# Copies of the cache windows issued beneath the second prompt attention and the first feed-forward part, and the final norm's factor applied after the turn into rows

### What does this kernel compute?

```python
def rms_norm(x, g):
    xf = x.astype(jnp.float32)
    y = xf * lax.rsqrt(jnp.mean(xf * xf, axis=-1, keepdims=True) + RMS_EPS)
    return (y * g.astype(jnp.float32)).astype(x.dtype)

def squared_relu_mlp(h, w_up, w_down):
    return jnp.square(jax.nn.relu(h @ w_up)) @ w_down

# per layer:  x = x + mixer(rms_norm(x));  x = x + squared_relu_mlp(rms_norm(x));  at the end y = rms_norm(x)
# each cache window of the sample rows, dilated groups of layer 0 (the window branch of layer 1 alike):
        kv_all = jnp.concatenate([bufs[g], qkv[:, :, g, 1:3]], axis=1)
        keep = min(window, past_len + nt)
        new_bufs.append(kv_all[:, kv_all.shape[1] - keep:])
```

### What does the change do?

Three parts.

1. SP's copies. 20 copies behind block 86 are gone. In the first feed-forward part a copy stands behind every second block instead of every third (16 for 10). 7 copies stand behind the window loads of sample sub-step 2 and 8 behind those of sub-step 3, that is at the start of the second prompt attention. The rest follow block 87 and on as before (25 for 26).
2. The last down product. Its fourth round is written out (`down(3, kg)`), and behind each of its first three blocks PE does `last_rows` for two chunks: sum of squares and the turn into rows, of `hT` = `xT` times gain, not yet scaled. The turned rows stay in PSUM banks 2 to 6.
3. The final factor. PE turns the variance into columns (4 small matmuls), the root, reciprocal and Newton step run on 128 x 3 numbers, and DVE and ACT scale half of the row tiles each while evacuating them. Four stores in place of two, from `area`.

```diff
             shift(t["cache_a_win0"], t["a_win0_sample"], 1, 4064)
             shift(t["cache_b_win"], t["b_win_sample"], 1, 4088)
+            def copies(n):
+
+                for d, s in shifts[:n]:
+                    sp.dma_start(d, s).then_inc(S["copies_done"], 16)
+                del shifts[:n]
+
             def w_block(i):
                 k = [x for x in (B_AIN, B_AOUT, B_UP0, B_DN0, B_BIN, B_BOUT, B_UP1, B_DN1) if x <= i][-1]
                 j = i - k
...
                     freed(sp, i)
                     if i < 4:
                         window_loads(sp, i, p_landed)
+                        copies(7 if i == 2 else 8)
                     else:
                         page_loads(sp, i, range(SP_SEL), p_landed)
                     continue
...
                 if i < B_AOUT:
                     n_copies = 1 if i >= 4 and i % 4 else 0
                 elif B_UP0 <= i < B_BIN:
-                    n_copies = 1 if i % 3 == 0 else 0
+                    n_copies = 1 if i % 2 == 0 else 0
                 else:
-                    n_copies = {B_UP0 - 1: 16, B_UP1 - 1: 20}.get(i, 1 if i >= B_UP1 else 0)
-                for d, s in shifts[:n_copies]:
-                    sp.dma_start(d, s).then_inc(S["copies_done"], 16)
-                del shifts[:n_copies]
-            while shifts:
-                d, s = shifts.pop(0)
-                sp.dma_start(d, s).then_inc(S["copies_done"], 16)
+                    n_copies = {B_UP0 - 1: 16}.get(i, 1 if i >= B_UP1 else 0)
+                copies(n_copies)
+            copies(len(shifts))
             n_shift = 8 * (8 + 2 + 1 + 1)
             sp.wait_ge(S["copies_done"], 16 * n_shift)
...
                 for c in range(2 * n_blk - 2, 2 * n_blk):
                     sumsq(n, c)
+            def last_rows(c):
+
+                sumsq(4, c)
+                pe.wait_ge(S["h_ready"], 4 * DC + c + 1)
+                for rt in range(RT):
+                    pe.transpose(bk[2 + 2 * rt + c // 4][:, c % 4 * P:(c % 4 + 1) * P], hT[:, c, rt * P:(rt + 1) * P], ident[:, :])
+                pe.matmul(bk[6][32 * (c // 4):32 * (c // 4) + NB, c % 4 * P:(c % 4 + 1) * P], hT[:, c, SEQ:R], ident[:, :], start=True, stop=True).then_inc(S["last_turned"], 1)
+
             def mlp(layer, blk_up, e_up, blk_dn, e_dn):
                 pe.wait_ge(S["h_ready"], DC * (2 * layer + 2))
                 with pe.Fori(0, 4) as it:
...
                                                start=(c == 0), stop=(c == DC - 1))
                             mm.then_inc(S["gemm_done"], 1)
                 pe.wait_ge(S["up_ready"], 32 * (layer + 1))
-                with pe.Fori(0, 4) as nb:
+
+                def down(nb, kg):
+
+                    blk = blk_dn + kg
+                    pe.wait_ge(w_landed[blk % NW], nb * 16 + 16 * (blk // NW + 1))
+                    for half in range(2):
+                        if kg == 0:
+                            pe.wait_ge(S["gemm_evac"], nb * 2 + (e_dn + half - 1))
+                        for c in range(DC):
+                            f = kg * DC + c
+                            mm = pe.matmul(bk[half][:, 0:R], wring[:, blk % NW, c, half * P:(half + 1) * P], upT[:, f * R:(f + 1) * R],
+                                           start=(f == 0), stop=(f == FC - 1))
+                        mm.then_inc(S["gemm_done"], 1)
+
+                with pe.Fori(0, 4 - layer) as nb:
                     for kg in range(4):
-                        blk = blk_dn + kg
-                        pe.wait_ge(w_landed[blk % NW], nb * 16 + 16 * (blk // NW + 1))
-                        for half in range(2):
-                            if kg == 0:
-                                pe.wait_ge(S["gemm_evac"], nb * 2 + (e_dn + half - 1))
-                            for c in range(DC):
-                                f = kg * DC + c
-                                mm = pe.matmul(bk[half][:, 0:R], wring[:, blk % NW, c, half * P:(half + 1) * P], upT[:, f * R:(f + 1) * R],
-                                               start=(f == 0), stop=(f == FC - 1))
-                            mm.then_inc(S["gemm_done"], 1)
+                        down(nb, kg)
+                if layer == 1:
+                    for kg in range(4):
+                        down(3, kg)
+                        if kg < 3:
+                            last_rows(2 * kg)
+                            last_rows(2 * kg + 1)
             pe.wait_ge(S["o_evac"], 2 * H)
             pe.wait_ge(S["oa_ready"], 2 * NS)
...
             pe.wait_ge(S["ob_ready"], 2 * NS)
             product(B_BOUT, 4, E_BOUT, oT, 3)
             mlp(1, B_UP1, E_UP1, B_DN1, E_DN1)
-            for c in range(DC):
-                sumsq(4, c)
-            pe.wait_ge(S["h_ready"], 5 * DC)
-            for c in range(DC):
-                rows(84 + c, hT[:, c, :])
+            last_rows(6)
+            last_rows(7)
+            pe.wait_ge(S["var_ready"], 5)
+            for rt in range(RT):
+                pe.matmul(bk[7][:, 320 + rt:321 + rt], rv[:, 0, rt * P:(rt + 1) * P], ident[:, 0:1], start=True, stop=True)
+            for x in range(2):
+                mm = pe.matmul(bk[7][32 * x:32 * x + NB, 322:323], rv[:, 0, SEQ:R], ident[:, 0:1], start=True, stop=True)
+            mm.then_inc(S["col_done"], 1)
         @block.vector
...
             dve.wait_ge(S["gains_turned"], 1)
             dve.tensor_copy(gains[:, :], bk[2][:, 0:40]).then_inc(S["gains_ready"], 1)
-            GAIN = [0, 16, 8, 24]
+            GAIN = [0, 16, 8, 24, 32]
             def gained(n, c):
-                dve.wait_ge(S["gemm_evac"], (E_AIN, E_UP0, E_BIN, E_UP1)[n] - DC + c + 1)
+                dve.wait_ge(S["gemm_evac"], (E_AIN, E_UP0, E_BIN, E_UP1, E_ALL)[n] - DC + c + 1)
                 dve.tensor_scalar(hT[:, c, :], xT[:, c, :], gains[:, GAIN[n] + c:GAIN[n] + c + 1], None, ALU.mult).then_inc(S["h_ready"], 1)
             def norm_var(n):
...
                 for i in range(DC):
                     dve.wait_ge(S["gemm_done"], done_at(blk_dn) + 8 * (i // 2) + 7 + i % 2)
                     dve.tensor_tensor(xT[:, i, :], bk[i % 2][:, 0:R], xT[:, i, :], ALU.add).then_inc(S["gemm_evac"], 1)
-                    if n < 4:
-                        gained(n, i)
+                    gained(n, i)
             add_tiles(B_AOUT, 1)
             mlp(B_UP0, E_UP0, B_DN0, 2)
...
                                     src.rearrange("p j (c e) -> p c j e", e=2)[:, :, :, e]).then_inc(S["ob_ready"], 1)
             add_tiles(B_BOUT, 3)
+            link(dve.memset(cvar, 1.0))
             mlp(B_UP1, E_UP1, B_DN1, 4)
             norm_var(4)
-            norm_rstd(4)
-            for c in range(DC):
-                dve.scalar_tensor_tensor(hT[:, c, :], xT[:, c, :], gains[:, 32 + c:33 + c], y_r, ALU.mult, ALU.mult).then_inc(S["h_ready"], 1)
+            dve.wait_ge(S["col_done"], 1)
+            dve.tensor_copy(cvar[:, 0:2], bk[7][:, 320:322])
+            for x in range(2):
+                ins = dve.tensor_copy(cvar[32 * x:32 * x + NB, 2:3], bk[7][32 * x:32 * x + NB, 322:323])
+            ins.then_inc(S["cvar_ready"], 1)
+            dve.wait_ge(S["std_ready"], 5)
+            link(dve.reciprocal(crs, cstd))
+            link(dve.tensor_tensor(cstd, crs, crs, ALU.mult))
+            link(dve.tensor_tensor(cstd, cstd, cvar, ALU.mult))
+            link(dve.tensor_scalar(cstd, cstd, -0.5, 1.5, ALU.mult, ALU.add))
+            dve.tensor_tensor(crs, crs, cstd, ALU.mult).then_inc(S["col_ready"], 1)
+            dve.wait_ge(S["col_ready"], 1)
+            dve.wait_ge(S["last_turned"], DC)
+            for rt in range(RT):
+                dve.tensor_scalar(y_rows[:, rt, 0:512], bk[2 + 2 * rt][:, :], crs[:, rt:rt + 1], None, ALU.mult).then_inc(S["y_evac_d"], 1)
+            dve.tensor_scalar(y_rows[0:NB, 2, 0:512], bk[6][0:NB, :], crs[0:NB, 2:3], None, ALU.mult).then_inc(S["y_evac_d"], 1)
         @block.scalar
...
             squares_of(3)
             norm(3)
             squares_of(4)
-            norm(4)
-
-            y = wring.rearrange("p i c n -> p (i c n)")[:, 0:3 * D].rearrange("p (t n) -> p t n", t=3)
-            for c in range(DC):
-                r = 84 + c
-                act.wait_ge(S["rows_turned"], r + 1)
-                b = bk[2 + r % 2]
-                nc.scalar.copy(y[:, 0:2, c * P:(c + 1) * P], b[:, 0:SEQ].rearrange("p (t n) -> p t n", t=RT))
-                nc.scalar.copy(y[0:NB, 2, c * P:(c + 1) * P], b[0:NB, SEQ:SEQ + P]).then_inc(S["rows_evac"], 1)
-            act.wait_ge(S["rows_evac"], 92)
-            act.dma_start(t["y_prompt"].rearrange("a (t p) n -> p (a t) n", p=P), y[:, 0:2, :]).then_inc(S["rows_stored"], 16)
-            act.dma_start(t["y_sample"].rearrange("b a n -> (b a) n"), y[0:NB, 2, :]).then_inc(S["rows_stored"], 16)
-            act.wait_ge(S["rows_stored"], 16 * 18)
+            act.wait_ge(S["cvar_ready"], 1)
+            nc.scalar.activation(cstd, cvar, ACT.Sqrt).then_inc(S["std_ready"], 1)
+            act.wait_ge(S["col_ready"], 1)
```

(19 more changed lines are left out.)

### Where does the old version spend its time?

The page is one execution under the profiler, slowest core; times in us unless marked ns, Lnnn a source line. Parts: engine busy times, 40 slices in busy tenths (PEclk is TensorE's granted clock), DMA queues, the critical chain, the costliest instruction groups (busy, mean ns, idle before and its releaser), DMA issues.

```text
span 1786.1 us, 23452 instructions
## 1 busy us (share of the span) xinstructions
PE 1573.9 (88%) x8593; PEld 1276.7 (71%) x8593; DVE 661.4 (37%) x1526; ACT 389.7 (22%) x1179; POOL 203.4 (11%) x301
## 2 busy tenths in 40 slices
PE   6999998999899999999999999999776800889996
PEld 5877787668788888878888878676544600778885
DVE  2256412158823210036767631554655200112001
ACT  1111111133320000026666511453322100000001
POOL 1100000112401000001111100453242000000000
PEclk8899999999999999989999999998899855999998
DMA  5599999999779976687999423201588999999740
GB/s 172 207 354 381 408 383 342 376 366 333 250 142 257 315 253 235 208 137 116 145 139 145 127 76 108 95 1 48 199 300 281 350 329 328 369 373 375 292 141 24
DMA packets 170946, 423.33 MB, mean 237 GB/s; under 512 B 10376, under 2 KB 131536, under 8 KB 168032
## 3 DMA queue, kind: packets, MB, share of 16 engines
q1 hardware_dynamic: 147840, 344.27, 59.2%
q0 software_dynamic: 19312, 67.47, 14.2%
q10 hardware_dynamic: 3696, 10.32, 1.6%
HBM read 413.88 MB, written 192.48 MB: 339 GB/s over the span
## 4 chain that ended last, share of the span: by engine, by line
PE 70%; SPq 12%; DMA 7%; DVE 6%; issue 2%; ACT 1%; POOL 0%; ACTq 0%; DVEq 0%; POOLq 0%
PE bank L621 18%; PE bank L787 13%; SPq L499 10%; PE bank L774 9%; PE bank L703 4%; PE bank L806 2%; PE bank L857 2%; PE bank L854 2%; PE bank L859 2%; DMA a_win_sample<-oT 2%; PE bank L714 2%; PE bank L658 2%; DMA cring<-cache_b_kv 1%; PE bank L751 1%; DMA a_win_sample<-area 1%
## 5 line engine op out<-in xcount | busy, mean ns | idle before, releaser
L621 PE MATMUL bank<-hT,wring 128*128 128x264 f32 (+1 forms) x1488 | 353.7, 393 | 0.5 <-DVE area L1333 0.5
L774 PE MATMUL bank<-hT,wring 128*128 128x264 f32 x1024 | 232.8, 390 | 108.1 <-DMA wring<-mlp_w_up 108.1
L621 PEld LDWEIGHTS bank<-hT,wring 128*128 128x128 f32 (+1 forms) x1488 | 279.1, 192 | 66.8 <-issue 8.2
L774 PEld LDWEIGHTS bank<-hT,wring 128*128 128x128 f32 x1024 | 195.3, 192 | 145.5 <-issue 104.4
L787 PE MATMUL bank<-area,wring 128*128 128x264 f32 x1024 | 228.4, 386 | 2.8 <-DVE area L1285 2.8
L787 PEld LDWEIGHTS bank<-area,wring 128*128 128x128 f32 x1024 | 194.6, 190 | 36.6 <-DVE area L1283 3.6
L1649 ACT ACTIVATE turned<-xT 128x264 f32<-128x264 f32 x40 | 16.9, 423 | 649.9 <-DVE xT L1289 565.1
L1283 DVE SCALAR_TENSOR_TENSOR area<-bank,rv 128x264 f32 x64 | 27.7, 432 | 274.7 <-PE bank L774 274.4
L1289 DVE TENSOR_TENSOR xT<-bank,xT 128x264 f32<-128x264 f32 x16 | 6.9, 432 | 220.3 <-PE bank L787 220.3
L562 POOL TENSOR_SCALAR area<-ident,small 128x128 f32<-128x128 f32 x96 | 56.3, 603 | 179.9 <-DVE small L1366 179.9
L621 PE MATMUL bank<-oT,wring 128*128 128x264 f32 x256 | 61.9, 400 | 0.9 <-DVE oT L1630 0.5
(11 more groups left out here) (311 smaller groups left out, 2319.6 us busy)
## 6 DMA issues: line engine op xcount, KB each, us to landing
a_win_sample<-cache_a_win SPq DMA_DIRECT2D x64, 2047.0 KB, 21.3
wring<-a_w_in SPq DMA_DIRECT2D x36, 1024.0 KB, 13.4
wring<-mlp_w_up SPq DMA_DIRECT2D x32, 1024.0 KB, 13.4
wring<-mlp_w_down SPq DMA_DIRECT2D x32, 1024.0 KB, 5.1
a_win_sample<-cache_a_win SPq DMA_DIRECT2D x16, 2044.0 KB, 20.2
cring<-cache_a_win POOLq DMA_DIRECT2D x24, 1024.0 KB, 11.3
cring<-cache_b_kv POOLq DMA_DIRECT2D x62, 256.0 KB, 6.5
cring<-cache_b_kv SPq DMA_DIRECT2D x50, 256.0 KB, 7.6
```

Of the source, the lines that this page charges most:

```text
L621: mm = pe.matmul(bk[half if bank is None else bank][0:width, 0:R], wring[:, blk % NW, c, half * P:half * P + width], rhs[:, c, :], start=( ...
L774: mm = pe.matmul(bk[half][:, 0:R], wring[:, blk % NW, c, half * P:(half + 1) * P], hT[:, c, :], start=(c == 0), stop=(c == DC - 1))
```

### How fast was the old version?

| what | value |
|---|---|
| median of 3 runs | 1796.68 us (1793.05, 1796.68, 1798.58) |
| the profiled execution | 1787.76 us |
| its span, first to last instruction | 1786.1 us |
| PE busy / weight load busy | 1573.9 us (88%) / 1276.7 us (71%) |
| DVE / ACT / POOL busy | 661.4 / 389.7 / 203.4 us |
| mean granted clock of PE | 0.942 of full speed |
| DMA queue of SP | 344.27 MB |
| HBM read and written | 413.88 MB, 192.48 MB |

### What was expected?

PE idles while an up weight waits behind 20 copies in SP's queue. 1786.1 - 112.9 + 0 + 0 + 3.5 - 3.3 = 1673.4 us span; 1.7 more gives 1675.1, plus 4.5 offset gives 1680; range 1666 to 1700.

### Faster or slower?

Run time went down by 6.6%.

The changed kernel takes 1677.39 us (median of 4 runs, 1676.13 to 1680.73), the kernel before 1797.38 (4 runs, 1793.05 to 1798.58). The ratio of the two is 0.9339, with a 95% interval of 0.9318 to 0.9360. 1680 was predicted. The profiled execution took 1680.73 us, its span is 1679.0.

A forecast was written before the change was run, and what follows sets the result against it.

The forecast's parts named there:

- The hole, -112.9: Second feed-forward part: PE's wait for up weights queued behind 20 copies goes, its up product falling from 228.2 to 115.3 us.
- Second attention, 0: Second prompt attention: 15 copies and the window loads fit SP's empty 111 us and slow nothing, 0 us.
- The upper end, 20: Second prompt attention: at 8.3 us a copy, transfers end 26 us too late, partly hidden, costing 20 us.
- First feed-forward part, +3.5: First up product: extra copies ahead of blocks 46 and 47 make their weights late, +3.5 us, ends 0 and 14.
- So block 46 is late by 1 to 1.5 us: First up product: copies ahead of block 46's weight use up its half us of room, delaying it 1 to 1.5 us.
- The end, -3.3: Kernel's end: 10.2 us less behind the last down product, 6.9 more inside it, net -3.3, ends -8 and +2.
- the first only behind ACT's third scaling: Kernel's end: the first of four store issues, 0.39 us each, would come only after ACT's third scaling.
- The sum: Whole kernel: the span of 1786.1 us plus all terms gives a predicted span of 1673.4 us.
- A: Rival: weights still late in the second up product and first feed-forward part, 20 us more, 1700; chance 0.14.
- B: Rival: the hole only moves; slow copies or sticking issue beneath second attention delay pages, total about 1770; chance 0.05.
- C: Rival: PE granted only 1.2 GHz through the second feed-forward part, +230 us, 1910 in all; chance 0.02.
- D: Rival: the small edits decide; a worse tail moves the total by 5 us at most; no chance of its own given.

The follow-up runs named there:

- before, again: The kernel before, unchanged, profiled a second time: one execution, 1867.06 us, with its attention at half clock.

### Why was the prediction right, and where it wasn't?

**The hole, -112.9.** Right. From the start of layer 1's output product to the last down product's start it was 1649.1 - 1385.5 = 263.6 us before and 1547.5 - 1397.1 = 150.4 after, -113.2. That the 20 copies caused it is shown by leaving them out. That a weight with a copy behind it, at 8.3 us a pair against 7.1 of PE, is covered by the lead: the second up product took 115.5 us in all nine profiles without the hole.

**Second attention, 0.** The mechanism held: the copies end before 1242, and PE's busy time in the same 100 us is 96.68 against 96.34. From the end of the input product to the last matmul of the prompt attention it is 110.8 us in the changed kernel and 110.9 before. The upper end, 20, has its nearest measure in the run of 21 copies, 12 us.

**First feed-forward part, +3.5.** The number came near (3.9 in this profile), the reason was wrong, and so it was luck: the second profile of the changed kernel has 1.8, and the second one of the kernel before has 3.8 with no copy more. I had the lateness of blocks 46 and 47 from the extra copies. Measured in the changed kernel, one wait, and the issue of block 47, whose weight took 23.1 us to land (16.9 in rows 7):

```profile
PE bank L787 <- DMA wring<-mlp_w_up: 1.9, 1, 1.9
```

```profile
wring<-mlp_w_up SPq DMA_DIRECT2D x1, 1024.0 KB, 23.1
```

But the same pause came at block 46 without any extra copy (copies left out: 119.6; before, again: 119.3), and with the copies kept away (119.5). It is POOL's pages beside a weight with half a us of room: that profile of before in which the room just held was the exception (nine of the ten profiles with the pages in place have the wait), and the step "So block 46 is late by 1 to 1.5 us", put down to the extra copies, charges the change with something that the kernel before has too. The copies decide at most which block it is: 47 where one stands behind 46, 46 where none does. And a wait of 1.9 us costs 3.9, with a fall of the clock behind it, which the sum didn't have:

```profile
575.00:590.00 15.00, 15.00 (x69) 12.68 (x67) 3.46 (x8) 0.00 (x0) 0.00 (x0) 1.00 1.06 159
590.00:600.00 10.00, 8.08 (x30) 6.38 (x29) 1.73 (x4) 0.00 (x0) 0.00 (x0) 0.83 1.04 368
```

In the 10 us from 590 the granted clock is 0.83. In the other profiles waits of 1.9 to 2.8 us cost 3.8 to 4.7, each with 0.83 over some 10 us behind it; waits of 1.2, 1.4 and 1.6 us cost 1.4, 1.6 and 1.8, without a fall.

**The end, -3.3.** Measured -5.5. The 6.9 for the sums and turns inside the product was 7.1. The chain behind it was put at 12.6 and is 10.2: the term mis-sized is the stretch to the last store, 8.5 in the sum and 1675.51 + 1.23 - 1668.8 = 7.9 measured, and then the 4.1 from the last issue to the end, which is 2.3, probably because the stores are issued sooner, which no run tried. The sum names the right steps, but as a change it isn't mainly the factor's own chain (1.6 of the 12.6) but what no longer stands behind the factor (9.1). And "the first only behind ACT's third scaling" was wrong: it was issued at 1674.20, ahead of it.

**The sum.** 1673.4 us of span were predicted, 1679.0 measured: +0.4 in the first up product, +0.6 before it, +0.2 and -2.4 at the end, -0.3 in the hole, +0.2 between the first down product and layer 1's input product, and +6.9 between the input and the output product of layer 1 (266.8 against 259.9), which I had put at 0. That the median came within 3 us of the 1680 is luck: the span was 5.6 longer than the sum, but the median lies 3.3 below the changed kernel's profiled execution, its slowest, where I had put it 4.5 above, as that of before was its fastest.

The 6.9 lies wholly in the sample attention. The prompt attention takes 110.8 or 110.9 us in all six profiles at full clock; the sample attention, from there to the output product, takes 149.0 and 152.4 without copies beneath the prompt attention (before; 20 copies left out) and 152.4, 152.5, 156.0 and 156.3 with 15 of them. It isn't pages that the copies made late: the last copy has landed by 1240 in the changed kernel, and no engine waits for a DMA in the sample attention of any of the six. In the six profiles whose prompt attention ran at half clock, the sample attention takes 151.3 and 154.7 without copies and 152.6 to 154.6 with 15 or 21, so the two ranges overlap; a smaller part that goes with the copies in some other way can't be excluded. In the sample attention the clock falls and rises again. A stretch of it, before and in the changed kernel:

```profile
1305.70:1325.70 20.00, 12.00 (x114) 7.83 (x118) 13.28 (x29) 4.84 (x15) 7.96 (x16) 0.91 0.88 290
```

```profile
1310.80:1330.80 20.00, 13.80 (x102) 8.22 (x102) 11.18 (x26) 4.26 (x12) 6.75 (x13) 0.74 0.76 255
```

PE does 114 matmuls in 20 us at a granted 0.91, and 102 at 0.74. That the clock is the cause of the 6.9 us is argued from this, not shown, and 259.9 is a single profile.

**Rivals.** A held in its small form only (1.2 to 2.8 us of waits), B not: 37.10 us of issue are the sticking that it spoke of, and nobody waited. POOL's pages, which B had suffering beside the copies, took 13.0 us to land in the changed kernel, 14.1 with the copies kept away and 11.5 before: it was the weight beside them that came late. C: the clock was 1.00 through the second feed-forward part. But half clock for most of a stage does exist in this kernel, in the attention, and in the kernel before too. D: the end moved the total by 5.5, half a us more than its most.

### What carries over to other kernels?

Work that nobody waits for, in a queue that is served in order, must not stand ahead of a load that somebody does: place it by the stretches' DMA share where that is near zero, and count that it ends before the queue's next needed load, here 15 copies of 6.6 us in a gap of 111; with six more the kernel took 12 us longer. Before a change is charged with a small wait, look whether the kernel before has it too in another execution: a load with half a us of room was late in nine of ten here. Work moved from behind a product into it gains nothing where PE is busy in either place; what gained was taking work from behind the last result that everything waits for, here the norm's factor, by applying it last.

### What did the runs show of the hardware?

- Waits of PE of 1.9 to 2.8 us in a run of solid matmuls (five profiles) were followed by a lower grant, a mean of 0.83 over some 10 us that hold both levels, and cost 1.8 to 2.0 us more than their length; waits of 1.2 to 1.6 us (four profiles) weren't, and cost 0.2 more.
- Half of full speed, the level of 1.2 GHz, was granted through most of the second attention while PE was busy nearly all the time (before, again: 0.53 from 1140 to 1240, busy for 99.25 of 100 us). It came in six of the twelve profiles, with and without DMA traffic beneath, in both kernels. In two of them the clock stayed at half until about the attention's end; in the other four it came back some 30 to 40 us ahead of it. The prompt attention took 158.0 to 187.7 us in these profiles, and 110.8 or 110.9 in the others. What decides it was not tried.
- With many large transfers of its queue not yet landed, SP was held in the issue of a copy: 117.97 us before, 37.10 after, and 8.25 us at the worst in the first up product. At how many transfers it begins was not measured. It cost nothing where SP's next load wasn't due.
